# Attention probabilities turned by a product with a diagonal instead of by a transpose

## The chip, the cores and the metric

The kernel runs on one core of a Trainium2 chip. What counts is the time of one execution on the device, in microseconds. A core has five engines that run side by side and wait for each other through semaphores: TensorE (PE: matrix products from SBUF into the eight PSUM banks), VectorE (DVE), ScalarE (ACT), GpSimd (POOL) and SyncE (SP, which starts the DMA transfers here). In the profile, PEld are PE's loads of the stationary operand; they overlap PE's products.

## The reference

A block of two layers over 256 latent tokens and 256 context tokens of width 1024. Each layer has a norm, three token mixers (latent attention with 8 heads, neighborhood attention with 4 heads, a Fourier mix), a gated merge, a second norm and a mixture of 16 experts. The change lies in the two attentions, which do the same thing to a block of scores:

```python
def one_block(qblk):
    s = jnp.einsum('bqhd,bkhd->bhqk', qblk, k, preferred_element_type=jnp.float32) * scale
    p = jax.nn.softmax(s, axis=-1).astype(v.dtype)
    return jnp.einsum('bhqk,bkhd->bqhd', p, v)
```

Latent queries see 512 keys (latent and context), context queries, which there are in layer 0 only, 256 keys. The neighborhood attention adds a bias to the scores of its latent keys. Everything is float32.

## The kernel before, in words

Weights are streamed from HBM in pieces of 1 MB into a ring of five; ACT and DVE split each into a high and a low part (L518, L878), and PE multiplies in three products (L1438 to L1440). Attention is done by items: one head and one kind of query, always 256 queries in two blocks of 128 (`qb`), with `nk` = 4 or 2 blocks of 128 keys. Layer 0 has 24 items: 16 of the latent attention, in the order two of four key blocks, two of two, and so on, then 8 of the neighborhood attention in the same order. Layer 1 has 12, all of four key blocks. That is 24 long items (512 keys) and 12 short ones (256 keys).

The order on each engine is written out by hand, as three loops over the items that run at a distance from each other:

- PE, step i: `scores(i + 2)` (L1682, L1688, for the neighborhood items also a product with the bias, L1693), `turn_probs(i + 1)` (L1707) into banks 4 and 5, `values(i)` (L1723) into bank 6, two items into one result. In layer 0 there is a piece of the conditioning in between at most steps: `turn_rows` (L1523) ahead of the turn, `condition` (L1515) behind the values.
- ACT, step i: `out_high(i - 3)` (L746) for every second item, `turned(i - 2)` (L734, copy of bank 4), `softmax(i)` (L722: the exponential with its row sum).
- DVE, step i: `out_low(i - 3)` (L1137) for every second item, `turned(i - 2)` (L1125, copy of bank 5, long items only), `normalise(i - 1)` (L1109 the reciprocal of a row sum, L1110 the scaling of the probabilities by it), a small piece of the conditioning (L968), `maxima(i)` (L1100, L1101).

`normalise` raises `prob_done` after the second block; PE waits for that in front of each turn. `prob`, `probT` and `smx` have two places, item by item in turn. Elsewhere the kernel has a product with a diagonal too: in the routing of the experts DVE multiplies the identity by a column (L1314, `diag`), and PE multiplies a matrix of ones by it (L1851), six 128x128 products in the program.

Of the kernel before, what the change touches and what calls it, by code (L numbers as in the profile page):

```python
# [6 lines left out]
F32 = mybir.dt.float32  # L7
F32R = mybir.dt.float32r
ALU = mybir.AluOpType
# [3 lines left out]
P = 128  # L13
# [4 lines left out]
T = S_LAT + S_CTX  # L18
# [40 lines left out]
def build(nc, wts, xin, vecs, rope, dft, biases, out):  # L59
    ctx = ExitStack()  # L60
    with ctx:
# [4 lines left out]
        def place(name, shape, dt, off=None):  # L66
            size = 4 * int(np.prod(shape[1:]))
            o = at[0] if off is None else off
            if off is None:
                at[0] += size + (-size) % 32  # L70
            return nc.alloc_sbuf_tensor_at(name, shape, dt, offset=o)
# [11 lines left out]
        sq_at = at[0]  # L83
# [3 lines left out]
        ident = place("ident", [P, P], F32)  # L87
# [9 lines left out]
        smx = place("smx", [P, 4, 8], F32)  # L97
# [7 lines left out]

        q = place("q", [P, HEADS, T], F32, A0)
        lat_hi = place("lat_hi", [P, 3, T], F32R, A0 + 16 * K1)
        lat_lo0 = place("lat_lo0", [P, T], F32R, A0 + 22 * K1)
        lat_lo12 = nc.alloc_sbuf_tensor_at("lat_lo12", [P, 2, T], F32R, offset=sq_at)
        lat_lo = [lat_lo0, lat_lo12[:, 0, :], lat_lo12[:, 1, :]]  # L110
# [7 lines left out]
        prob = place("prob", [P, 2, 2, T], F32, A0 + 76 * K1)  # L118
# [49 lines left out]
        bank = [ctx.enter_context(nc.psum_tensor(f"bank{i}", [P, 512], F32)) for i in range(8)]  # L168
# [5 lines left out]
        full = [sem(f"bank_full{i}") for i in range(8)]  # L174
# [84 lines left out]
        def nth(b, was):  # L259

            return was + 1 - sum(n < was for n in of_chunk[b])
# [602 lines left out]
        def _(dve):  # L864
# [125 lines left out]
            for l in range(DEPTH):  # L990
                nq = T if l == 0 else S_LAT
                L = plan[l]
# [6 lines left out]
                b, was = L["kvlat"][1]  # L999
# [9 lines left out]
                b, was = L["qss"][0]  # L1009
# [15 lines left out]
                b, was = L["kvss"][0]  # L1025
# [10 lines left out]
                for i in range(1, nq // P, 2):  # L1036
                    b, was = L["navu"][i]
                    nc.vector.tensor_copy(u[:, i, :], bank[b][:, CW:2 * CW]).then_inc(uv_done, 1)
                for i in (1, 3):
                    b, was = L["navu"][i]  # L1040
# [40 lines left out]
                b, was = L["vup"][1]  # L1081
                dve.wait_ge(full[b], nth(b, was))
                nc.vector.tensor_copy(v[:, 1, :], bank[b][:]).then_inc(free[b], 1)
                b, was = L["vup"][3]
# [19 lines left out]
                def normalise(i):  # L1104
                    kind, h, q0, k0, nk = its[i]
                    for qb in range(2):

                        dve.wait_ge(exp_done, 2 * (n0 + i) + qb + 1)
                        link(nc.vector.reciprocal(smx[:, i % 2, 6 + qb:7 + qb], smx[:, i % 2, 4 + qb:5 + qb]))  # L1109
                        ins = nc.vector.tensor_scalar(prob[:, i % 2, qb, 0:nk * P], prob[:, i % 2, qb, 0:nk * P],  # L1110
                                                      smx[:, i % 2, 6 + qb:7 + qb], None, ALU.mult)
                    ins.then_inc(prob_done, 1)

                def turned(i):
# [47 lines left out]
                for j in range(N_MERGE):  # L1162
# [4 lines left out]
                    for c in range(2):  # L1167
# [5 lines left out]
                        for a in range(3):  # L1173
# [3 lines left out]
                            b, was = M["br"][3 * c + a]  # L1177
# [12 lines left out]
                for j in range(N_OUT):  # L1190
# [8 lines left out]
                    for c in range(2):  # L1199
                        b, was = L["out"][j][c]  # L1200
                        for st in range(nq // S_LAT):
                            t = slice(st * S_LAT, (st + 1) * S_LAT)
                            ins = nc.vector.scalar_tensor_tensor(
                                out=x[:, 2 * j + c, t], in0=bank[b][:, t], scalar=mod[:, l, 16 + 2 * j + c, st:st + 1],
                                in1=x[:, 2 * j + c, t], op0=ALU.mult, op1=ALU.add)
# [22 lines left out]
                b, was = L["score"][0]  # L1228
# [45 lines left out]
                b, was = L["rank"][0]  # L1274
# [38 lines left out]
                for t in range(nt):  # L1313
                    ins = nc.vector.tensor_scalar(diag[:, t, :], ident[:], slot[:, t:t + 1], None, ALU.mult)  # L1314
# [14 lines left out]
                for kb in range(KB):  # L1329
                    b, was = L["gs"][KB + kb]  # L1330
                    dve.wait_ge(full[b], nth(b, was))
                    nc.vector.tensor_copy(h_lo[:, kb, :], bank[b][:]).then_inc(free[b], 1)
                b, was = L["gsl"][0]
# [46 lines left out]
                for i in range(n_it + 1):  # L1380
                    hs = step_halves(l, i)
                    if i == 1:
                        for kb in range(KB):
                            b, was = L["gx"][2 * kb + 1]
# [33 lines left out]
            b, was = last_norm[1]  # L1418
# [8 lines left out]
        def _(pe):  # L1427
# [105 lines left out]
            for l in range(DEPTH):  # L1533
                nq = T if l == 0 else S_LAT
                L = plan[l]
# [41 lines left out]
                for half in range(4):  # L1577
                    s = s0 + 4 + half // 2
                    pe.wait_ge(lo_done, 2 * s + half % 2 + 1)
                    for i, res in enumerate(L["navu"]):  # L1580
                        b, was = res
# [4 lines left out]
                        for kb in (2 * half, 2 * half + 1):  # L1586
                            wh, wl = wide(s, kb % 4, 0, n, 512)
                            ins = three(bank[b][:, 0:n], h_hi[:, kb, t], h_lo[:, kb, t], wh, wl, kb == 0, kb == KB - 1)
# [108 lines left out]
                def turn_probs(i):  # L1697
                    kind, h, q0, k0, nk = its[i]
                    pe.wait_ge(prob_done, n0 + i + 1)
                    for half in range(nk // 2):  # L1700
                        b, was = L["PT"][i][half]
                        claim((b, was))
                        for a in range(2):
                            kb = 2 * half + a
                            for qb in range(2):
                                o = a * S_LAT + qb * P
                                ins = nc.tensor.transpose(bank[b][:, o:o + P], prob[:, i % 2, qb, kb * P:(kb + 1) * P],  # L1707
                                                          ident[:])
                        ins.then_inc(full[b], 1)

                def values(i):
# [34 lines left out]
                for j in range(N_MERGE):  # L1746
# [4 lines left out]
                    for half in range(2):  # L1751
                        pe.wait_ge(lo_done, 2 * s + half + 1)
                        for c in range(2):
                            for a, (k0, k1) in (((0, (0, 4)),), ((1, (4, 6)), (2, (6, 8))))[half]:
                                b, was = M["br"][3 * c + a]
                                claim((b, was))
                                for kb in range(k0, k1):
                                    wh, wl = wide(s, kb, c * P)
                                    ins = three(bank[b][:, 0:nq], wh, wl, o_sp[:, kb, 0, 0:nq], o_sp[:, kb, 1, 0:nq],
                                                kb == k0, kb == k1 - 1)  # L1760
                        ins.then_inc(w_used, 1)
                    s += 1
                for j in range(N_OUT):
                    for res in L["out"][j]:
                        claim(res)
                    for a in range(2):
                        pe.wait_ge(lo_done, 2 * s + a + 1)

                        for c, (b, was) in enumerate(L["out"][j]):
                            for kb in range(4 * a, 4 * a + 4):  # L1770
# [3 lines left out]
                                ins = three(bank[b][:, 0:nq], wh, wl, m_hi[:, kb, 0:nq], m_lo[:, kb, 0:nq],  # L1774
                                            kb == 0, kb == KB - 1)
# [25 lines left out]
                b, was = L["score"][0]  # L1801
# [264 lines left out]
```

## Time and profile before

| | |
|---|---|
| Median of 3 timed runs | 1409.07 us (1408.21 to 1409.91) |
| The profiled execution | 1407.64 us, span 1405.9 us, mean granted clock 0.958 |
| PE busy | 1295.9 us, 92% of the span |
| DVE busy | 886.5 us, 63% |
| ACT busy | 695.8 us, 49% |
| Chain that ended last, by engine | PE 83%, DVE 11%, ACT 3%, issue 2% |

The span is the time from the first to the last instruction of the profiled execution. A line such as L1707 is the line of the kernel's text; a row `bank<-ident,prob` says which tile is written, then the moving and the stationary operand. The granted clock is that of PE as a share of its full speed, 2.4 GHz: 0.50 is its lower level, 1.2 GHz. Ends of PE's products are modelled and overlap their successors, so the distance between two starts says more than the duration of one.

### The profile page before, as it was taken

To read this page: it belongs to the slowest core of one execution; us is meant where nothing else is said; L and a number is where in the kernel's file an instruction comes from. 1 tells how busy PE (TensorE), PEld (TensorE's weight loads), DVE (VectorE), ACT (ScalarE), POOL (GpSimd) and SP (SyncE) were. 2 spreads that over 40 slices of the span, in tenths; PEclk is the share of its full clock that TensorE was granted. 3 is DMA by queue.
4 is the path that set the end of the run, shared out by engine and by line. 5 is a ranking of instruction groups with operands and counts; after the bars stand their busy time and mean duration, and the time that the engine had idled before them with its cause. 6 is when DMAs were issued, how large, how long until landed. Compare 5 with 4: busy or idle time off the path is not lost.

```text
span 1405.9 us, 18189 instructions
## 1 busy us (share of the span) xinstructions
PE 1295.9 (92%) x6790; PEld 1012.4 (72%) x6790; DVE 886.5 (63%) x1466; ACT 695.8 (49%) x1064; POOL 14.7 (1%) x28
## 2 busy tenths in 40 slices
PE   5999898989999988799999998899989986999996
PEld 4786555558888865688888886785479974788885
DVE  3655534342444245669999887667645656699985
ACT  3433333342332225358887666444343544588863
POOL 0100000000000000000000000100000000000000
PEclk9999999999999998899999999899999997899997
DMA  7722676642233211059999786332025540699980
GB/s 283 294 91 90 240 300 242 254 164 90 90 102 109 90 60 60 3 221 368 368 367 348 286 315 238 122 110 72 1 73 185 179 140 25 229 370 365 372 309 31
DMA packets 38277, 269.00 MB, mean 191 GB/s; under 512 B 4208, under 2 KB 5360, under 8 KB 5936
## 3 DMA queue, kind: packets, MB, share of 16 engines
q1 hardware_dynamic: 37232, 263.39, 51.2%
q0 software_dynamic: 960, 4.46, 0.8%
q8 instruction: 56, 0.92, 0.3%
q14 instruction: 29, 0.24, 0.0%
HBM read 266.78 MB, written 1.05 MB: 191 GB/s over the span
## 4 chain that ended last, share of the span: by engine, by line
PE 83%; DVE 11%; ACT 3%; issue 2%; DMA 0%; DVEq 0%; SPq 0%; ACTq 0%; PEldq 0%
PE bank L1438 20%; PE bank L1439 20%; PE bank L1440 20%; PE bank L1723 4%; PE bank L1515 3%; DVE lo L878 3%; PE bank L1707 2%; PE bank L1836 2%; PE bank L1682 2%; PE bank L1688 1%; PE bank L1924 1%; ACT w_hi L518 1%; PE bank L1795 1%; PE bank L1523 1%; DVE rt L1226 1%
## 5 line engine op out<-in xcount | busy, mean ns | idle before, releaser
L878 DVE TENSOR_TENSOR lo<-raw,w_hi 128x1024 fp32r<-128x1024 f32 x400 | 485.8, 1233 | 198.6 <-ACT w_hi L518 190.9
L518 ACT CAST w_hi<-raw 128x1024 fp32r<-128x1024 f32 x400 | 416.4, 1051 | 227.7 <-PE bank L1440 221.4
L1438 PE MATMUL bank<-h_hi,w_hi 128*128 128x512 f32 (+1 forms) x512 | 178.9, 349 | 14.0 <-DVE h_lo L938 8.8
L1439 PE MATMUL bank<-h_lo,w_hi 128*128 128x512 f32 (+1 forms) x512 | 177.2, 346 | 0.0
L1440 PE MATMUL bank<-h_hi,lo 128*128 128x512 f32 (+1 forms) x512 | 176.8, 345 | 0.0
L1438 PE MATMUL bank<-w_hi,h_hi 128*128 128x512 f32 (+1 forms) x320 | 127.5, 399 | 0.0
L1439 PE MATMUL bank<-lo,h_hi 128*128 128x512 f32 (+1 forms) x320 | 124.5, 389 | 0.0
L1440 PE MATMUL bank<-w_hi,h_lo 128*128 128x512 f32 (+1 forms) x320 | 123.9, 387 | 0.0
L1438 PEld LDWEIGHTS bank<-h_hi,w_hi 128*128 128x128 f32 x512 | 98.1, 192 | 33.2 <-issue 14.2
L1440 PEld LDWEIGHTS bank<-h_hi,lo 128*128 128x128 f32 x512 | 98.1, 192 | 11.7
L1439 PEld LDWEIGHTS bank<-h_lo,w_hi 128*128 128x128 f32 x512 | 98.2, 192 | 11.2
L722 ACT ACTIVATE prob<-bank,smx 128x512 f32<-128x512 f32 (+1 forms) x72 | 44.3, 616 | 92.7 <-DVE smx L1101 88.7
L1438 PE MATMUL bank<-w_hi,hdT_hi 128*128 128x512 f32 x192 | 76.2, 397 | 3.5 <-DVE hdT_lo L1359 3.5
L1440 PE MATMUL bank<-w_hi,hdT_lo 128*128 128x512 f32 x192 | 76.0, 396 | 0.0
L1439 PE MATMUL bank<-lo,hdT_hi 128*128 128x512 f32 x192 | 75.9, 395 | 0.0
L1440 PEld LDWEIGHTS bank<-w_hi,h_lo 128*128 128x128 f32 x320 | 60.8, 190 | 13.0
L1438 PEld LDWEIGHTS bank<-w_hi,h_hi 128*128 128x128 f32 x320 | 60.7, 190 | 11.8
L1439 PEld LDWEIGHTS bank<-lo,h_hi 128*128 128x128 f32 x320 | 60.8, 190 | 11.1
L784 ACT CAST m_hi<-g 128x512 fp32r<-128x512 f32 (+1 forms) x16 | 8.2, 513 | 114.4 <-DVE g L1182 114.4
L1178 DVE TENSOR_TENSOR g<-g,bank 128x512 f32<-128x512 f32 (+1 forms) x48 | 26.5, 553 | 53.2 <-PE bank L1440 48.5
L1438 PE MATMUL bank<-m_hi,w_hi 128*128 128x512 f32 (+1 forms) x128 | 45.2, 353 | 11.2 <-DVE m_lo L1186 11.2
L1707 PE MATMUL bank<-ident,prob 128*128 128x128 f32 x240 | 35.6, 290 | 20.2 <-DVE prob L1110 20.2
(230 smaller groups left out, 2169.7 us busy)
## 6 DMA issues: line engine op xcount, KB each, us to landing
raw<-weights SPq DMA_DIRECT2D x248, 1024.0 KB, 5.0
x<-tokens SPq DMA_DIRECT2D x2, 1024.0 KB, 6.1
nab<-na_bias POOLq DMA_DIRECT2D x2, 1024.0 KB, 8.3
rp<-rope POOLq DMA_DIRECT2D x2, 512.0 KB, 5.4
ft<-dft POOLq DMA_DIRECT2D x2, 512.0 KB, 6.0
out<-x SPq DMA_DIRECT2D x4, 256.0 KB, 2.2
fd<-dft POOLq DMA_DIRECT2D x2, 128.0 KB, 6.4
vec<-vectors SPq DMA_DIRECT2D x1, 176.0 KB, 2.4
```

The lines of the kernel that those rows point to most:

```text
L518: nc.scalar.copy(w_hi[:, g % N_HI, :], raw[:, ring_slot[c], o:o + HALF]).then_inc(hi_done, 1)
L722: nc.scalar.activation(prob[:, i % 2, qb, 0:nk * P], bank[b][:, 0:nk * P], ACT.Exp, bias=smx[:, i % 2, 2 + qb:3 + qb], scale=scale, accum_ ...
L878: nc.vector.tensor_tensor(lo[:, ring_slot[c], o:o + HALF], raw[:, ring_slot[c], o:o + HALF], w_hi[:, g % N_HI, :].bitcast(F32), ALU.subtra ...
L1178: link(nc.vector.tensor_tensor(g3[:, a, c, 0:nq], g3[:, a, c, 0:nq], bank[b][:, 0:nq], ALU.mult))
L1438: nc.tensor.matmul(o, l_hi, r_hi, start=start, stop=False)
L1439: nc.tensor.matmul(o, l_hi, r_lo, start=False, stop=False)
L1440: return nc.tensor.matmul(o, l_lo, r_hi, start=False, stop=stop)
L1515: ins = nc.tensor.matmul(o[32 * j:32 * j + 32, :], cs[:, kb, :], raw[:, ring_slot[p], kb * CW:(kb + 1) * CW], start=(a == 0), stop=(a == 1))
L1682: ins = nc.tensor.matmul(bank[b][:, 0:nk * P], q[:, h, t], k[:, h, k0:k0 + nk * P], start=True, stop=True)
L1707: ins = nc.tensor.transpose(bank[b][:, o:o + P], prob[:, i % 2, qb, kb * P:(kb + 1) * P], ident[:])
L1723: ins = nc.tensor.matmul(bank[b][r:r + 64, 0:S_LAT], vv[:, k0 // P + kb, h * w:(h + 1) * w], probT[:, i % 2, kb, :], start=(kb == 0), stop ...
L1836: ins = nc.tensor.matmul(bank[b][:], h[:, t, kb * P:(kb + 1) * P], perm[:, t, 0:4 * P], start=(t == 0), stop=(t == nt - 1))
```

## The change

The probabilities are no longer scaled. DVE multiplies the identity by the column of reciprocal sums, which gives a 128x128 diagonal `scale_of` (two places, two blocks each, in the memory of `rinv`, which the attention doesn't use otherwise), and PE turns the unscaled probabilities by an ordinary product with that diagonal: the block of probabilities is the stationary operand, the diagonal the moving one, so that the block comes out turned, each column multiplied by its query's reciprocal sum. `prob_done` is now raised when both diagonals are there. Before it overwrites a diagonal, DVE waits until the turn of two items earlier is done.

```diff
--- before.py
+++ after.py
@@ -105,6 +105,7 @@
 
         q = place("q", [P, HEADS, T], F32, A0)
         lat_hi = place("lat_hi", [P, 3, T], F32R, A0 + 16 * K1)
+        scale_of = nc.alloc_sbuf_tensor_at("scale_of", [P, 2, 2, P], F32, offset=sq_at + 4 * 2 * T)
         lat_lo0 = place("lat_lo0", [P, T], F32R, A0 + 22 * K1)
         lat_lo12 = nc.alloc_sbuf_tensor_at("lat_lo12", [P, 2, T], F32R, offset=sq_at)
         lat_lo = [lat_lo0, lat_lo12[:, 0, :], lat_lo12[:, 1, :]]
@@ -1107,8 +1108,11 @@
 
                         dve.wait_ge(exp_done, 2 * (n0 + i) + qb + 1)
                         link(nc.vector.reciprocal(smx[:, i % 2, 6 + qb:7 + qb], smx[:, i % 2, 4 + qb:5 + qb]))
-                        ins = nc.vector.tensor_scalar(prob[:, i % 2, qb, 0:nk * P], prob[:, i % 2, qb, 0:nk * P],
-                                                      smx[:, i % 2, 6 + qb:7 + qb], None, ALU.mult)
+                        if i >= 2 and qb == 0:
+                            for b, was in L["PT"][i - 2]:
+                                dve.wait_ge(full[b], nth(b, was))
+                        ins = nc.vector.tensor_scalar(scale_of[:, i % 2, qb, :], ident[:], smx[:, i % 2, 6 + qb:7 + qb], None,
+                                                      ALU.mult)
                     ins.then_inc(prob_done, 1)
 
                 def turned(i):
@@ -1704,8 +1708,8 @@
                             kb = 2 * half + a
                             for qb in range(2):
                                 o = a * S_LAT + qb * P
-                                ins = nc.tensor.transpose(bank[b][:, o:o + P], prob[:, i % 2, qb, kb * P:(kb + 1) * P],
-                                                          ident[:])
+                                ins = nc.tensor.matmul(bank[b][:, o:o + P], prob[:, i % 2, qb, kb * P:(kb + 1) * P],
+                                                       scale_of[:, i % 2, qb, :], start=True, stop=True)
                         ins.then_inc(full[b], 1)
 
                 def values(i):
```

No instruction changes its place; some are replaced. In the changed kernel the lines behind the diff's second part stand one to four lower. First DVE in layer 0, before the change, around the scaling of a short item (L1137 the low part of a head output, L1109 and L1110 reciprocal and scaling):

```order
L1137 TENSOR_TENSOR o_sp<-bank,o_sp 128x256 [waits ohi_done]
L1109 RECIPROCAL smx<-smx 128x1 [waits pta_done,exp_done]
L1110 TENSOR_SCALAR prob<-prob,smx 128x256 [waits chain]
L1109 RECIPROCAL smx<-smx 128x1 [waits exp_done]
L1110 TENSOR_SCALAR prob<-prob,smx 128x256 [waits chain]
L968 TENSOR_TENSOR mod<-bank,vec 128x4 [waits ada_turned]
```

The same place with the change:

```order
L1141 TENSOR_TENSOR o_sp<-bank,o_sp 128x256 [waits ohi_done]
L1110 RECIPROCAL smx<-smx 128x1 [waits pta_done,exp_done]
L1114 TENSOR_SCALAR scale_of<-ident,smx 128x128 [waits bank_full5,bank_full4,chain]
L1110 RECIPROCAL smx<-smx 128x1 [waits exp_done]
L1114 TENSOR_SCALAR scale_of<-ident,smx 128x128 [waits chain]
L969 TENSOR_TENSOR mod<-bank,vec 128x4 [waits ada_turned]
```

The two scalings have become two products of the identity with a column, and the first waits for banks 4 and 5 as well. On PE, the first turns of layer 0 before (L1682 are scores, L1707 the turn of a long item, eight blocks):

```order
L1682 MATMUL bank<-k,q 128x512 [waits bank_free7,bank_free1,bank_free3]
L1707 MATMUL bank<-ident,prob 128x128 [waits bank_free4,prob_done]
L1707 MATMUL bank<-ident,prob 128x128 x3
L1707 MATMUL bank<-ident,prob 128x128 [waits bank_free5]
L1707 MATMUL bank<-ident,prob 128x128 x3
L1682 MATMUL bank<-k,q 128x256 [waits bank_free7,bank_free0]
L1682 MATMUL bank<-k,q 128x256 [waits bank_free7,bank_free0,bank_free1]
```

and with the change:

```order
L1686 MATMUL bank<-k,q 128x512 [waits bank_free7,bank_free1,bank_free3]
L1711 MATMUL bank<-scale_of,prob 128x128 [waits bank_free4,prob_done]
L1711 MATMUL bank<-scale_of,prob 128x128 x3
L1711 MATMUL bank<-scale_of,prob 128x128 [waits bank_free5]
L1711 MATMUL bank<-scale_of,prob 128x128 x3
L1686 MATMUL bank<-k,q 128x256 [waits bank_free7,bank_free0]
L1686 MATMUL bank<-k,q 128x256 [waits bank_free7,bank_free0,bank_free1]
```

The eight blocks stand at the same place with the same waits; the moving operand is the diagonal, and the instruction is an ordinary product.

## Rows read from the trace of the kernel before

**Rows 1.** The page: busy time and share of each engine; the chain by engine.

```profile
PE 1295.9 (92%) x6790; PEld 1012.4 (72%) x6790; DVE 886.5 (63%) x1466; ACT 695.8 (49%) x1064; POOL 14.7 (1%) x28
...
PE 83%; DVE 11%; ACT 3%; issue 2%; DMA 0%; DVEq 0%; SPq 0%; ACTq 0%; PEldq 0%
```

**Rows 2.** Windows: stretch, us; busy time (instructions) by engine; granted clock; DMA share; GB/s.

```profile
144.00:238.00 94.00, 85.37 (x737) 54.60 (x738) 40.29 (x145) 33.55 (x88) 0.00 (x0) 1.00 0.72 269
238.00:310.00 72.00, 63.77 (x446) 37.63 (x446) 28.50 (x96) 26.50 (x61) 0.00 (x0) 0.91 0.62 234
962.00:1034.00 72.00, 63.19 (x257) 33.55 (x255) 46.72 (x117) 30.19 (x70) 0.00 (x0) 0.98 0.04 15
```

**Rows 3.** Waits of PE: us in total, times, longest us.

```profile
PE bank L1707 <- DVE prob L1110: 20.2, 14, 3.0
```

**Rows 4.** Groups by line and shape, PE: busy us, mean ns; idle before.

```profile
L1707 PE MATMUL bank<-ident,prob 128*128 128x128 f32 x240 | 35.6, 290 | 20.2 <-DVE prob L1110 20.2
...
L1851 PE MATMUL bank<-diag,ones 128*128 128x128 f32 x12 | 1.8, 288 | 0.0
```

**Rows 5.** Groups by line and shape, DVE.

```profile
L1110 DVE TENSOR_SCALAR prob<-prob,smx 128x512 f32<-128x512 f32 x48 | 23.3, 486 | 1.7
...
L1110 DVE TENSOR_SCALAR prob<-prob,smx 128x256 f32<-128x256 f32 x24 | 8.5, 353 | 0.8
...
L1314 DVE TENSOR_SCALAR diag<-ident,slot 128x128 f32<-128x128 f32 x6 | 1.3, 280 | 0.0
```

**Rows 6.** Timeline of PE, layer 1: start us, us from first to last; idle before.

```profile
974.73 1.04 PE L1707 MATMUL bank<-ident,prob 128*128 128x128 f32 x8
975.70 1.94 PE L1723 MATMUL bank<-probT,v 128*64 128x256 f32 x8
...
980.67 1.09 PE L1707 MATMUL bank<-ident,prob 128*128 128x128 f32 x8 [0.78 <-DVE prob L1110]
```

**Rows 7.** The chain that ended last, layer 1: start us, us, what.

```profile
974.89 0.87 PE bank L1707 x8
975.77 1.89 PE bank L1723 x8
```

**Rows 8.** Timeline around the broadcast L1851, layer 0.

```profile
592.41 1.14 PE L1851 MATMUL bank<-diag,ones 128*128 128x128 f32 x8
...
593.31 0.48 PE L1438 MATMUL bank<-w_hi,h_hi 128*128 128x512 f32 x1
```

**Rows 9.** Timeline of layer 1, DVE rows.

```profile
967.86 0.68 DVE L1125 COPY probT<-bank 128x512 f32<-128x512 f32 x1
...
978.51 0.68 DVE L1125 COPY probT<-bank 128x512 f32<-128x512 f32 x1
...
980.13 0.49 DVE L1110 TENSOR_SCALAR prob<-prob,smx 128x512 f32<-128x512 f32 x1
```

**Rows 10.** Timeline of PE, attention of layer 0.

```profile
171.98 1.09 PE L1707 MATMUL bank<-ident,prob 128*128 128x128 f32 x8 [1.72 <-DVE prob L1110]
...
213.69 0.66 PE L1707 MATMUL bank<-ident,prob 128*128 128x128 f32 x4
...
218.83 1.09 PE L1707 MATMUL bank<-ident,prob 128*128 128x128 f32 x8 [1.56 <-DVE prob L1110]
...
257.18 1.97 PE L1707 MATMUL bank<-ident,prob 128*128 128x128 f32 x8 [1.41 <-DVE prob L1110]
259.07 3.68 PE L1723 MATMUL bank<-probT,nav 128*64 128x256 f32 x8
...
292.73 2.57 PE L1723 MATMUL bank<-probT,nav 128*64 128x256 f32 x8
...
303.77 0.67 PE L1707 MATMUL bank<-ident,prob 128*128 128x128 f32 x4 [2.20 <-DVE prob L1110]
```

**Rows 11.** Windows around two waits of layer 0 (columns as in rows 2).

```profile
257.00:259.00 2.00, 1.82 (x8) 1.57 (x8) 1.23 (x7) 1.01 (x4) 0.00 (x0) 0.50 1.01 365
...
290.80:292.70 1.90, 1.87 (x8) 1.57 (x8) 1.08 (x6) 1.06 (x4) 0.00 (x0) 0.50 1.02 431
```

## The prediction

> **What bounds the kernel now.** I read the busy shares first: PE is busy 92% of the span and DVE 63%, and the chain that ended last is 83% PE [rows 1]. A share is an average, so I then cut out the two attention stages, the only places the change touches: layer 0 from about 136 to 310 us, in two windows from 144 us on, and layer 1 from 962 to 1034. PE is busy 85.4 of 94 us, 63.8 of 72 and 63.2 of 72; DVE has more than a third of each stretch free [rows 2]. The list of waits then says what DVE costs PE: in front of the turning line L1707, PE waits 14 times for the scaled probabilities of L1110, 20.2 us in all [rows 3]. There are 36 items, hence 36 turns; at 22 of them PE comes later than DVE. So a microsecond added to PE is paid nearly everywhere, one taken from DVE is earned at 14 places at most.
>
> **What is removed and added on DVE.** L1110 goes: 48 scalings of 512 columns at 486 ns and 24 of 256 at 353. In their place stand 72 multiplications of the 128x128 identity by a column. That very shape is in the trace, L1314: identity times a column, 280 ns [rows 5]. An item has two of them in a row, so the way from the row sums to "probabilities ready" is shorter by 2 x 206 = 0.41 us for an item with 512 keys (24 items) and by 2 x 73 = 0.15 us with 256 keys (12 items). DVE work falls by 24 x 0.41 + 12 x 0.15 = 11.6 us.
>
> The new wait (the diagonal of item i must not overwrite what the turn of item i-2 reads) costs nothing: just ahead of it in DVE's queue stands the copy of item i-1's turned probabilities, or for short items a wait for ACT's copy of them, and both come later than the turn of item i-2. If it did block, DVE's next maxima, and with them ACT's exponentials, would stand behind it.
>
> **What is added on PE.** The transpose is one instruction: L1707 counts 240, and 24 items x 8 blocks + 12 x 4 is 240. A product of two f32 operands is two instructions: the broadcast L1851 forms 6 products of 128x128 by its code (4 blocks of 128 tokens in layer 0, 2 in layer 1) and has 12 instructions in the trace [rows 4]. What counts is the distance from start to start, not the 270 to 390 ns of one instruction, which overlap. Eight transposes take the line from 974.73 to 975.70, 0.97 us to the first product of values [rows 6]; the chain gives their net pace as 0.87/8 = 109 ns [rows 7]. Eight instructions of L1851 run from 592.41 to 593.31, 0.90/8 = 112 ns [rows 8]. So one transpose is 109 ns and one product 2 x 112 = 225 ns: 116 ns more each, 0.93 us more for a long item, 0.46 for a short one, and 240 x 0.116 = 27.8 us in all.
>
> The bounds of that price: below, 0 if the product were to run as one instruction; above, the product of 256 columns, whose eight instructions start at 975.70 and whose two per product take 0.47 us by the chain (1.89/8 = 236 ns each) [rows 6, 7]. I take L1851: same width, same types, same engine.
>
> The Trainium skill ("TensorE: Matmul & The Clock Gate", Terms) says that the transpose mode is 4x faster for FP32. By that rule a product would take 4 x 109 = 436 ns and the sum would grow by 78 us instead of 27.8; the trace's own 128-column product disagrees, with 225.
>
> **What of it lies beside other work.** (1) At nine of the 14 waits, all of long items, the chain that PE waits for starts at the end of the product of values (or of a conditioning product) of two turns earlier. In layer 1: values end, ACT copies the head output, DVE takes its low part and copies the turned probabilities (978.51), then come reciprocal and scaling twice (the last from 980.13 to 980.62) [rows 9], then PE at 980.67 [rows 6]. The turn of the item before stands ahead of that product of values in PE's order, so its extra time doesn't hide in the wait; it shifts the start of the chain too. The wait itself only gets shorter, by 0.41: PE sat idle 0.78 us by the row [rows 6], more than that, so all of it is earned. The other seven are alike (1.72 us of idleness at 171.98, 1.41 at 257.18) [rows 10]. Eight places, 8 x 0.41 = 3.3 us; the ninth is under (3).
> (2) At each layer's start, two waits. The first turn starts 0.2 us earlier (only the second scaling counts, the first stands before ACT's second sum). It then takes 16 instructions instead of 8, ends about 0.7 us later, and DVE's copy of it, which in before starts at 967.86 right after the maxima [rows 9], starts about 0.3 us later; the second item's chain gives 0.41 back. So the second turn starts about 0.1 us earlier although the first grew by 0.93: twice 0.93 hidden and twice 0.06 earned, 2.0 us.
> (3) At 218.83 [rows 10] the chain comes from DVE's maxima through ACT's exponentials, and a short turn at 213.69 stands beside it on PE, not ahead of it. That turn grows by 0.46 inside PE's 1.56 us of idleness, and the scalings give 0.41: 0.9 us.
> (4) At 303.77, a short item with 2.20 us of wait [rows 10]: 0.15 us.
> I assume no saving at the other 22 turns: DVE and ACT are early there already, and a longer turn makes them earlier still.
>
> **The sum.** 27.8 - 3.3 - 2.0 - 0.9 - 0.15 = +21.5 us. The profiled execution took 1407.64 (span 1405.9 and 1.7 around it), so 1429.1 for its like; the median of the three timed runs is 1.4 us above it, so 1430.5.
>
> **The clock is the unknown term.** After some of the long waits the granted clock is at its lower level, 1.2 GHz: 0.50 from 257 to 259 and from 290.8 to 292.7 [rows 11]; ahead of both PE had been idle. There eight transposes took 1.97 us where they took 1.09 at 171.98, and the values 3.68 and 2.57 [rows 10] instead of 1.94 [rows 6]. Over the stages the grant is 0.91 from 238 to 310 and 0.98 in layer 1 [rows 2]: 0.09 x 72 + 0.02 x 72 = 7.9 us of clock, of which PE, busy 0.88 of the time, felt about 7. If all of that goes, the sum is 14.5. If the drops stay, each long turn inside one pays its 0.93 twice (two places, +1.9), and one new drop like that at 291 costs about 1.5 (0.88 on the transposes, 0.63 on the values), two of them 3: up to +5. I take 0, since the waits only shrink, by about a third. The Trainium skill's same page, Part 4, says that the full clock "doesn't engage for transpose-mode"; from 144 to 238 us, with 84 transposes by the code, the granted clock is 1.00 [rows 2], so the trace doesn't bear that out as it stands; by that rule the drops would go with the transposes, which is rival 1.
>
> **The rivals.**
> 1. The drops in clock go, since PE is idle for less and turns with products: 1430.5 - 7 = 1423.5. For it: every drop follows a wait. Against: the waits remain.
> 2. New drops, or the old ones around longer turns: +5, 1435.5. For it: the stage has the same gaps at other times.
> 3. The waits swallow more: were all 20.2 us of waiting filled with the added work, +27.8 - 20.2 = 7.6, that is 1416.7. Against: the chains start behind the lengthened turns.
> 4. The other side: a product with a diagonal runs as a single instruction at the transpose's 109 ns. Then PE pays nothing, 9 x 0.41 + 4 x 0.06 + 0.15 = 4.1 us are earned, and the time is 1405.0. It decides from a price per product of 17 ns above the transpose (4.1 us over 240) downward. For it: PE's line has the same shapes in and out. Against: every f32 product in the trace is doubled [rows 4].
> 5. Four passes, 436 ns each: 240 x 0.327 = 78.5, less about 9 for what then hides in the six places of (1) to (3) and the DVE savings: 1478.
>
> **How the numbers follow.** Forecast 1430.5: 0.57. Rival 1: 0.20; rival 2: 0.12; rival 3: 0.05; rival 4: 0.03; rival 5: 0.03. The range should leave out rivals 4 and 5 and most of 3, and take in the spread of rivals 1 and 2 with 2 us for runs: 1420 to 1438. Within 0.2% is 2.8 us, about what a measurement of this kernel can tell from no change. Only rival 4 lies on the faster side, and 4.1 us is just beyond it: faster 0.02, same 0.02, slower 0.96.
>
> **What would show it.** 480 instructions on the turning line, start to start 112 ns, hence 1.9 us from the first instruction of a long turn to the next line where it was 0.97; DVE's new line at 280 ns x 72; PE's wait for it down from 20.2 to about 14 us at the same 14 places; layer 1's attention longer by 12 x 0.93 - 0.93 - 3 x 0.41 - 0.06 = 8.9 us and layer 0's by 12.6; nothing else longer. I am wrong if the turn's pace is not 112 ns, if PE no longer waits there at all, or if the stages outside attention change.

## The result, and the profile after

The changed kernel takes 1433.71 us (median of 4 runs, 1432.54 to 1435.61) against 1408.71 for the kernel before (4 runs): 25.0 us more, ratio 1.0177 (95% interval 1.016 to 1.0195). Forecast were 1430.5 and +21.5. The profiled execution took 1434.54 us, span 1432.6, which is 26.7 us more span than before.

The page of the changed kernel, busy shares and chain, answers to [rows 1]:

```profile
PE 1326.2 (93%) x7030; PEld 1047.0 (73%) x7030; DVE 875.4 (61%) x1466; ACT 695.9 (49%) x1064; POOL 14.7 (1%) x28
...
PE 84%; DVE 11%; ACT 3%; issue 2%; DMA 0%; DVEq 0%; SPq 0%; ACTq 0%; PEldq 0%
```

PE has 240 more instructions and 30.3 us more to do, DVE 11.1 us less; the chain is PE's to a point more. The groups by line and shape put PE's part into one line (columns as in [rows 4]):

```profile
L1711 PE MATMUL bank<-scale_of,prob 128*128 128x128 f32 x480 | 67.3, 296 | 14.1 <-DVE scale_of L1114 14.0
```

and DVE's into another, as in [rows 5]:

```profile
L1114 DVE TENSOR_SCALAR scale_of<-ident,smx 128x128 f32<-128x128 f32 x72 | 20.6, 286 | 2.5
```

480 instructions where there were 240, and 286 ns for the diagonal where 280 was expected. PE's wait for DVE, as in [rows 3]:

```profile
PE bank L1711 <- DVE scale_of L1114: 14.0, 13, 2.6
```

Timeline of PE in layer 1, as in [rows 6]:

```profile
992.77 1.95 PE L1711 MATMUL bank<-scale_of,prob 128*128 128x128 f32 x16
994.64 1.94 PE L1727 MATMUL bank<-probT,v 128*64 128x256 f32 x8
...
999.22 2.05 PE L1711 MATMUL bank<-scale_of,prob 128*128 128x128 f32 x16 [0.35 <-DVE scale_of L1114]
...
1052.43 2.05 PE L1711 MATMUL bank<-scale_of,prob 128*128 128x128 f32 x16 [2.63 <-DVE scale_of L1114]
```

A long turn of 16 instructions takes 1.87 us to the next line (992.77 to 994.64) where eight transposes took 0.97. Within the turn the instructions start 112 ns apart, as forecast: the row lasts 1.95 us, its last instruction about 0.28 of them, and the other 1.67 are 15 distances. The step from the last one to the next line is longer, 205 ns (202 behind the transposes), so 1.87/16 is not the pace. The wait at 999.22, which answers to the one at 980.67, is 0.35 us where it was 0.78. In layer 0, as in [rows 10]:

```profile
174.25 3.68 PE L1711 MATMUL bank<-scale_of,prob 128*128 128x128 f32 x16 [1.20 <-DVE scale_of L1114]
177.87 1.94 PE L1727 MATMUL bank<-probT,v 128*64 128x256 f32 x8
...
213.60 1.14 PE L1711 MATMUL bank<-scale_of,prob 128*128 128x128 f32 x8
214.66 1.94 PE L1727 MATMUL bank<-probT,v 128*64 128x256 f32 x8
...
226.35 2.05 PE L1711 MATMUL bank<-scale_of,prob 128*128 128x128 f32 x16 [0.74 <-DVE scale_of L1114]
...
234.69 2.83 PE L1711 MATMUL bank<-scale_of,prob 128*128 128x128 f32 x16 [1.20 <-DVE scale_of L1114]
...
269.39 3.35 PE L1711 MATMUL bank<-scale_of,prob 128*128 128x128 f32 x16 [1.01 <-DVE scale_of L1114]
...
304.27 3.56 PE L1711 MATMUL bank<-scale_of,prob 128*128 128x128 f32 x16 [1.01 <-DVE scale_of L1114]
```

A short turn takes 1.06 us (213.60 to 214.66) where it took 0.56 to 0.59. Four long turns, at 174.25, 234.69, 269.39 and 304.27, ran partly or wholly at the lower clock and took 2.83 to 3.68 us instead of 2.05. The windows (columns as in [rows 2]) show the grant in the first of these and over the two attention stages:

```profile
174.30:177.70 3.40, 3.40 (x16) 3.40 (x16) 1.01 (x5) 1.13 (x4) 0.00 (x0) 0.50 0.81 323
136.00:324.70 188.70, 172.35 (x1345) 115.52 (x1344) 69.40 (x259) 63.34 (x158) 0.00 (x0) 0.96 0.61 229
979.00:1058.90 79.90, 72.77 (x353) 44.86 (x352) 42.19 (x117) 30.63 (x70) 0.00 (x0) 1.00 0.04 14
```

To see where the time lies I use the starts of the first scores and of the first product of the merge in either layer, and from there the length of each stage. Timeline of PE, the kernel before:

```profile
136.00 3.59 PE L1682 MATMUL bank<-k,q 128*128 128x512 f32 x8
...
309.47 0.47 PE L1438 MATMUL bank<-h_hi,w_hi 128*128 128x512 f32 x1 [2.31 <-DVE o_sp L1137]
...
962.00 3.60 PE L1682 MATMUL bank<-k,q 128*128 128x512 f32 x8
...
1034.23 0.36 PE L1438 MATMUL bank<-h_hi,w_hi 128*128 128x256 f32 x1 [1.42 <-DVE o_sp L1137]
```

and the changed kernel:

```profile
135.99 3.59 PE L1686 MATMUL bank<-k,q 128*128 128x512 f32 x8
...
324.73 0.77 PE L1442 MATMUL bank<-h_hi,w_hi 128*128 128x512 f32 x1 [3.21 <-DVE o_sp L1141]
...
979.02 3.60 PE L1686 MATMUL bank<-k,q 128*128 128x512 f32 x8
...
1058.91 0.36 PE L1442 MATMUL bank<-h_hi,w_hi 128*128 128x256 f32 x1 [1.63 <-DVE o_sp L1141]
```

| us | attention, layer 0 | attention, layer 1 | both | all the rest of the span |
|---|---|---|---|---|
| before | 173.47 | 72.23 | 245.70 | 1160.2 |
| changed | 188.74 | 79.89 | 268.63 | 1164.0 |
| difference | +15.27 | +7.66 | +22.93 | +3.8 |

So 22.9 of the 26.7 us lie in attention; 3.8 lie where no instruction was changed.

### The profile page after: what moved, and what is told of

Same layout as the page of the kernel before. It is cut to its first block, busy times and chain, and to the rows that moved or that the text cites. A ratio compares the mean times of both kernels' runs of the same rounds, so it can differ in the third digit from the quotient of the medians.

```text
span 1432.6 us, 18701 instructions
## 1 busy us (share of the span) xinstructions
PE 1326.2 (93%) x7030; PEld 1047.0 (73%) x7030; DVE 875.4 (61%) x1466; ACT 695.9 (49%) x1064; POOL 14.7 (1%) x28
## 4 chain that ended last, share of the span: by engine, by line
PE 84%; DVE 11%; ACT 3%; issue 2%; DMA 0%; DVEq 0%; SPq 0%; ACTq 0%; PEldq 0%
PE bank L1442 20%; PE bank L1443 19%; PE bank L1444 19%; PE bank L1711 4%; PE bank L1727 4%; PE bank L1519 3%; DVE lo L879 3%; PE bank L1840 2%; PE bank L1686 1%; PE bank L1692 1%; ACT w_hi L519 1%; PE bank L1928 1%; PE bank L1799 1%; PE bank L1527 1%; DVE rt L1230 1%
## 5 line engine op out<-in xcount | busy, mean ns | idle before, releaser
L1442 PEld LDWEIGHTS bank<-h_hi,w_hi 128*128 128x128 f32 x512 | 98.4, 192 | 34.3 <-issue 15.3
L1711 PE MATMUL bank<-scale_of,prob 128*128 128x128 f32 x480 | 67.3, 296 | 14.1 <-DVE scale_of L1114 14.0
L1711 PEld LDWEIGHTS bank<-scale_of,prob 128*128 128x128 f32 x480 | 61.9, 206 | 22.4 <-DVE scale_of L1114 20.8
```

The lines of the kernel that those rows point to most:

```text
L1442: nc.tensor.matmul(o, l_hi, r_hi, start=start, stop=False)
L1711: ins = nc.tensor.matmul(bank[b][:, o:o + P], prob[:, i % 2, qb, kb * P:(kb + 1) * P], scale_of[:, i % 2, qb, :], start=True, stop=True)
```

## The experiments

Theory A is that of the prediction: the price is PE's second instruction per block, and DVE's shorter chain earns a few microseconds back. Every whole-run ratio is to the kernel before as run beside it; stage lengths are read from each run's trace as above.

| run | ratio (95% interval) | attention, both layers | against before |
|---|---|---|---|
| changed kernel | 1.0177 (1.016 to 1.0195) | 268.6 | +22.9 |
| e1: diagonals on DVE, transpose on PE | 0.9975 (0.9961 to 0.9989) | 239.9 | -5.8 |
| e2: scaling on DVE, product on PE | 1.0184 (1.0165 to 1.0203) | 273.9 | +28.2 |
| e3: changed, one-pass type | 1.0003 (0.999 to 1.0017) | 246.0 | +0.3 |
| e4: before, low part later | 0.9879 (0.986 to 0.9897) | 228.4 | -17.3 |
| e5: half of the change | 1.0094 (1.0077 to 1.011) | 254.3 | +8.6 |
| e6: before, waits filled | 0.9977 (0.9965 to 0.999) | 240.4 | -5.3 |
| e7: changed, low part later | 1.0079 (1.0062 to 1.0096) | 253.1 | +7.4 |
| e8: one-pass type, low part later | 0.9907 (0.9891 to 0.9923) | 227.9 | -17.8 |

**e1, DVE's half of the change alone.**

```diff
-ins = nc.tensor.matmul(bank[b][:, o:o + P], prob[...], scale_of[:, i % 2, qb, :], start=True, stop=True)
+ins = nc.tensor.transpose(bank[b][:, o:o + P], prob[...], ident[:])
```

> The changed kernel, but PE turns by the transpose with the identity as before; DVE still makes the diagonals and PE still waits for them. The division by the row sums is left out. Theory A (the price is PE's 240 extra instructions, DVE's saving is worth about 4 us): 240 instructions on the turning line, 1404.6 us, 1402 to 1407. Rival B (the loss comes from DVE's side: the new wait for the turn of two items earlier, or the diagonal's place): stays near the changed kernel, 1425 to 1434.

Measured: 1408.41 us against 1410.59, 2.2 us faster; 5.8 us less in the attention stages. PE's waits in its trace:

```profile
PE bank L1711 <- DVE scale_of L1114: 13.6, 12, 2.6
```

Rival B falls: with the diagonals, the new wait and the diagonal's place all in it, the kernel is not slower. The size of the gain is between half (whole run) and one and a half (stages) of the 4 us expected. Of the 5.8 us in the stages 2.6 lie in layer 1, twice what the shorter waits give there by the forecast: this trace has no stretch at the lower clock in that stage, and the kernel before has one of 3.4 us.

**e2, PE's half alone.**

```diff
-ins = nc.tensor.transpose(bank[b][:, o:o + P], prob[...], ident[:])
+ins = nc.tensor.matmul(bank[b][:, o:o + P], prob[...], ident[:], start=True, stop=True)
```

> The kernel before, with DVE scaling the probabilities as before, but PE turns by an ordinary f32 product with the identity. Theory A: 480 instructions, 16 in about 1.9 us; 24 x 0.90 + 12 x 0.49 = 27.5 us, less about 2.3 hidden at the two starts and at the item without conditioning, so 1433.9, and 2 to 4 us slower than the changed kernel, which has the shorter DVE chain: 1433 to 1438. Rival B: 1408.7, no change.

Measured: 1436.22 against 1410.59, 25.6 us slower, and 28.2 us in the stages of its one trace, which is that of the longest of five runs (1441.01). Its turning line, by form:

```profile
L1707 PE MATMUL bank<-ident,prob 128*128 128x128 f32 x480 | 67.3, 295 | 19.0 <-DVE prob L1110 19.0
```

The whole loss of the change is here, with DVE untouched. In the stages the two halves add up to within 0.5 us: the product costs 28.2 us with DVE's scaling (e2 less before) and 28.7 with the diagonals (changed less e1); the diagonals earn 5.8 with the transpose and 5.3 with the product. By the ratios of the whole runs the diagonals earn less, 3.5 us with the transpose (0.9975) and 1.0 with the product (1.0184 less 1.0177, within the noise).

**e3, the product in one pass.**

```diff
-scale_of = nc.alloc_sbuf_tensor_at("scale_of", [P, 2, 2, P], F32, ...)
-prob = place("prob", [P, 2, 2, T], F32, ...)
+scale_of = nc.alloc_sbuf_tensor_at("scale_of", [P, 2, 2, P], F32R, ...)
+prob = place("prob", [P, 2, 2, T], F32R, ...)
```

> The changed kernel with probabilities and diagonals held in the type that PE multiplies in one pass (as the weights are); this rounds the probabilities. Theory A (what counts is the number of passes, not that the product is an ordinary one): 240 instructions, at most the transpose's 109 ns each, 1403 to 1406. Rival C (an ordinary product costs more than a transpose whatever its type, or the writes in that type are slower on ACT and DVE): 1412 to 1434.

Measured: 1411.42 against 1410.59, no change; neither range was met. The form shows one instruction per block again:

```profile
L1711 PE MATMUL bank<-scale_of,prob 128*128 128x128 f32 x240 | 37.8, 299 | 15.4 <-DVE scale_of L1114 13.6 <-ACTq L738 1.8
```

So the price of the product is its second instruction, and layer 1 is 1.8 us shorter than before (70.44). Rival C falls: the exponential takes 687 ns in either type and the diagonal 287 instead of 286, and the instructions start 112 ns apart, 3 ns more than transposes. That is also the distance of the two-instruction product, so theory A's count of passes is better put as a count of instructions. The kernel before has rows to show it, products of 8 columns and one-pass products of 256 columns, both at the full clock:

```profile
589.85 2.71 PE L1844 MATMUL bank<-g,perm 128*128 128x8 f32 x23
592.41 1.14 PE L1851 MATMUL bank<-diag,ones 128*128 128x128 f32 x8
...
1035.85 0.28 PE L1439 MATMUL bank<-h_lo,w_hi 128*128 128x256 f32 x1
1035.97 0.28 PE L1440 MATMUL bank<-h_hi,lo 128*128 128x256 f32 x1
```

Columns are those of the moving operand. The 23 instructions of 8 columns start 111 ns apart on average (589.85 to 592.41), the ones of 256 columns 120 ns: an instruction costs nearly the same in these rows, whatever it moves. Each brings its own 128x128 stationary block; whether the load of that block sets the distance is not shown by any run. What spoiled the gain in e3 is layer 0 (175.55): by the trace's clock records 24.4 us of it are at the lower level, 13.7 in the kernel before. The timeline of PE after one of its waits there:

```profile
171.33 1.83 PE L1711 MATMUL bank<-scale_of,prob 128*128 128x128 f32 x8 [1.21 <-DVE scale_of L1114]
173.08 3.68 PE L1727 MATMUL bank<-probT,v 128*64 128x256 f32 x8
```

Eight one-pass products in 1.75 us and the values in 3.68 are both the lower level. That the clock was low for longer with one-pass products is seen in this one trace; why is not settled.

**e4, the order on DVE.** The wait that DVE's saving shortens is itself made by DVE's order: the low part of the head output stands ahead of the scaling that PE waits for.

```diff
 for i in range(len(its) + 3):
-    if i >= 3:
-        out_low(i - 3)
     if 2 <= i < len(its) + 2:
         turned(i - 2)
     if 1 <= i <= len(its):
         normalise(i - 1)
+    if i >= 3:
+        out_low(i - 3)
```

> The kernel before with one move in DVE's order: the low part of the head output behind the scaling of the next item instead of ahead of it. Theory A (at the long waits PE waits for a chain that begins at the end of the values product and comes to DVE through that low part): the five long waits of layer 0 (1.72, 1.61, 1.61, 1.41, 1.41) and two of layer 1 (0.78 each) go, 9.3 us: 1399.4; with the drops of the clock behind them gone too, down to 1395. Rival D (the waits come from the maxima and the exponentials, so the order of the low part doesn't matter): 1408.7, or slower if bank 6 comes free late.

Measured: 1394.26 against 1410.59, 16.3 us faster. Its list of waits:

```profile
PE bank L1707 <- DVE prob L1110: 7.9, 6, 2.2
```

and its PE in layer 1, around a turn that waited in before:

```profile
977.48 1.94 PE L1723 MATMUL bank<-probT,v 128*64 128x256 f32 x8
979.72 1.95 PE L1682 MATMUL bank<-k,q 128*128 128x512 f32 x4 [0.30 <-PE bank L1723]
981.51 1.04 PE L1707 MATMUL bank<-ident,prob 128*128 128x128 f32 x8
```

Of 14 waits 6 are left, and of the eight others the five and two named are gone; the last turn of layer 1, which waited 3.0 us, now waits 1.2, put down to ACT. The turn at 981.51 answers to the one that waited at 991.33 in before; it follows the scores at once. The saving is more than the 9.3 us of listed waits, and a little more than the 13.7 with the clock: the last turn of layer 1 waits 1.9 us less too, and the listed idle time starts at a modelled end, so it can be less than the whole gap (this part is argued). In layer 0 only 3.4 us are left at the lower clock.

**e5, half of the change.**

```diff
-ins = nc.vector.tensor_scalar(scale_of[:, i % 2, qb, :], ident[:], smx[...], None, ALU.mult)
+if qb == 0:
+    nc.vector.tensor_scalar(prob[:, i % 2, qb, 0:nk * P], prob[:, i % 2, qb, 0:nk * P], smx[...], None, ALU.mult)
+else:
+    ins = nc.vector.tensor_scalar(scale_of[:, i % 2, qb, :], ident[:], smx[...], None, ALU.mult)
...
-ins = nc.tensor.matmul(bank[b][:, o:o + P], prob[...], scale_of[:, i % 2, qb, :], start=True, stop=True)
+if qb == 0:
+    ins = nc.tensor.transpose(bank[b][:, o:o + P], prob[...], ident[:])
+else:
+    ins = nc.tensor.matmul(bank[b][:, o:o + P], prob[...], scale_of[:, i % 2, qb, :], start=True, stop=True)
```

> Half of the change: of each item's two blocks of queries the first is scaled on DVE and turned by the transpose, the second goes by the diagonal and the product. Theory A (price per product, no other cost): 360 instructions on the turning line, half of the extra time on PE (0.45 us a long item, 0.25 a short one: 13.9 us, less about 1 hidden) and half of DVE's saving (2 to 3 us): about 10 to 12 us above the kernel before, ratio 1.007 to 1.0085. Rival E (a cost of changing between the two kinds on PE): above 1.010.

Measured: 1421.71 against 1409.55, 12.2 us, ratio 1.0094; 8.6 us in the stages of the one trace. The ratio lies between what A and E named, and its interval reaches into both. By the stages half of the change costs less than half of 22.9, but that trace is of the shortest of six runs (1417.44). So nothing calls for a cost of switching between the two kinds, and the whole runs don't exclude one of a few microseconds.

**e6, PE kept busy in the waits.**

```diff
+n_fill = {(0, 5): 6, (0, 9): 6, (0, 13): 6, (0, 17): 6, (0, 21): 6, (0, 23): 5, (1, 11): 7}.get((l, i), 0)
+if n_fill:
+    claim(L["PT"][i][0])
+    for _ in range(n_fill):
+        nc.tensor.matmul(bank[4][:, 0:P], ones[:], ident[:], start=True, stop=True)
 pe.wait_ge(prob_done, n0 + i + 1)
```

> The kernel before, with products of a matrix of ones and the identity that nobody reads put into PE's long waits: six in five waits of layer 0 (6 x 0.225 = 1.35 us, less than each wait), five and seven in the last wait of either layer. Theory F (the drops of the clock in attention come from PE standing idle there): the low stretches in the two attention stages (13.7 and 3.4 us) go, and with them 6 to 7 us of time. Rival G (they don't hang on these waits, or the fillers delay the turns): no change or up to 3 us slower.

Measured: 1406.93 against 1409.55, 2.6 us faster; 5.3 us in the stages. Timeline of PE, layer 0:

```profile
169.69 0.95 PE L1523 MATMUL bank<-pick,rows 128*128 128x2 f32 x8
170.50 1.58 PE L1703 MATMUL bank<-ident,ones 128*128 128x128 f32 x12
172.36 1.09 PE L1712 MATMUL bank<-ident,prob 128*128 128x128 f32 x8 [0.27 <-DVE prob L1110]
173.38 1.94 PE L1728 MATMUL bank<-probT,v 128*64 128x256 f32 x8
```

Products that nobody reads stand where PE waited 1.72 us [rows 10], and the turn and the values behind them run at full speed. By the clock records, 0.8 us of layer 0's attention and none of layer 1's is at the lower level, against 13.7 and 3.4. So the drops do follow PE's standing idle there (theory F), and rival G falls: filling these waits was faster than standing in them. Half of what the stages gain is missing in the whole run, and all of it in this trace, whose 1407.64 us are those of the trace before: outside attention it is 5.3 us longer.

**e7 and e8, the move together with the change and with the one-pass type.** Their edits are those of e4 on the changed kernel and on e3.

> The changed kernel with the move of the low part in DVE's order (as in the run that moved it alone, 16.3 us faster than before). Theory A: PE then waits for DVE at hardly any turn, so DVE's shorter chain earns nothing but the two starts; the whole price shows, 27.5 less 2 to 3: 25 us above that run, 9 us above the kernel before, ratio 1.005 to 1.0075. Rival H (DVE's saving still shortens the path by some 5 us): ratio 1.003 or less.

> The moved low part together with diagonals and probabilities in the one-pass type (this rounds the probabilities). Theory A: PE's turns at about 105 ns a block instead of 109 and DVE shorter where it no longer matters: within 2 us of the run that only moved the low part, ratio 0.986 to 0.989. Rival I (one-pass products leave the clock lower, as they did without the move, 24.4 us of the first attention stage at the lower level): 3 us or more above that run, ratio 0.990 or more.

Measured: e7 1421.06 and e8 1395.95, both against 1409.55. The waits of e7:

```profile
PE bank L1711 <- DVE scale_of L1114: 5.0, 5, 2.1
```

With most of the waits gone the change costs 24.7 us in the stages (e7 less e4), as A says; the whole runs say 28 (ratios 1.0079 and 0.9879), and e7's ratio lies just above A's range, well above H's. e8's ratio, 0.9907, is in rival I's range, but its mechanism is not in the trace: layer 0's attention takes 161.07 us (161.00 in e4) with 3.4 us at the lower level in both, and the stages are level with e4's. What e8 has more in the whole run lies outside attention or between chips, and stays open. The 105 ns per block in its expectation is 0.84 us over eight from the chain; by the starts it is 112, as in e3. Once PE hardly waits, the diagonals with a single instruction per block gain 0.5 us in the stages (227.9 against 228.4). Of the versions that keep float32, e4 is the fastest and beats both kernels.

**e9 to e12, both kernels again.** No edit: are the 3.8 us outside attention the change's?

> The kernel before, unchanged, for a second trace. In the first pair of traces the changed kernel is 3.8 us longer outside the two attention stages. Theory P (where the clock's low stretches fall outside attention differs from execution to execution, whatever the kernel): outside attention this run takes anything from 1160 to 1168 us, attention itself 245 to 247. Rival Q (the change itself lengthens the stages behind it): again about 1160.

> The changed kernel, unchanged, for a second trace. Theory P: outside attention 1160 to 1168 us, no closer to 1164 than the kernel before is, attention 267 to 270. Rival Q: some 4 us above the kernel before outside attention.

> The kernel before once more, as a third trace: the same expectations as for its second one. Its distance to the second says how much of 3.8 us two executions of one kernel differ by outside attention.

> The changed kernel once more, as a third trace: Theory P, within the spread of the others outside attention; Rival Q, above every run of the kernel before.

| span, us | attention | up to layer 0's and between the attentions | behind layer 1's | whole execution |
|---|---|---|---|---|
| before, first to third | 245.7, 246.0, 245.7 | 788.5, 794.4, 787.7 | 371.7, 371.4, 371.6 | 1407.64, 1413.48, 1406.75 |
| changed, first to third | 268.6, 266.8, 268.8 | 790.3, 789.4, 790.8 | 373.7, 373.8, 373.8 | 1434.54, 1431.76, 1435.45 |

Neither theory holds as it was put. Up to layer 1's attention, outside the stages, there is nothing but spread (787.7 to 794.4 for one kernel). Behind it the changed kernel is 2.1 us longer in all three traces, and each kernel agrees with itself within 0.3. It is neither the product nor the diagonal: e1, with transposes, has 373.7 there, and e6, the kernel before with fillers in attention alone, has 373.5, while e5, with half of the products and the diagonals, has 371.8. What differs is where the low stretches fall. Two of them, one at the last weight products of the merge and one at the first products of the routing of the experts (L1795), before (columns as in [rows 2]):

```profile
1133.70:1140.50 6.80, 3.77 (x17) 3.77 (x18) 4.16 (x9) 2.83 (x4) 0.00 (x0) 0.50 0.01 2
1161.00:1167.90 6.90, 4.81 (x11) 1.84 (x12) 4.21 (x11) 4.78 (x10) 0.00 (x0) 0.51 0.13 53
```

and the same two in the changed kernel:

```profile
1160.80:1167.60 6.80, 5.86 (x27) 5.86 (x28) 2.98 (x6) 3.87 (x5) 0.00 (x0) 0.50 0.12 17
...
1188.10:1194.90 6.80, 5.59 (x15) 1.89 (x14) 3.51 (x8) 3.63 (x8) 0.00 (x0) 0.50 0.01 2
```

and in e6:

```profile
1134.20:1141.00 6.80, 6.08 (x28) 6.08 (x29) 3.02 (x5) 3.87 (x5) 0.00 (x0) 0.50 0.14 34
1161.50:1168.30 6.80, 5.60 (x14) 1.95 (x14) 3.51 (x8) 3.63 (x8) 0.00 (x0) 0.50 0.00 0
```

The kernel before has 8.6 us of PE work in these two (3.77 and 4.81), the changed one 11.5 (5.86 and 5.59), all at half speed; e6 has 11.7 and e5 8.2. So the 2.1 us come when the stages ahead end at another time and the low stretches cover other work; a kernel that keeps the transpose pays them too. No run shifts the program and changes nothing else.

## Why the prediction was right, and which terms were off

Direction, mechanism and range held; the size was 3.5 us short. In the pair of traces the growth is 5.2 us above the forecast of 21.5: 1.4 in attention, about half of it PE's price, and 3.8 outside.

- *PE's price.* Forecast 112 ns per instruction and 27.8 us. The pace is 112 ns. To the next line, at full clock, a long turn is 0.91 to 0.96 us longer (0.94 on average) and a short one 0.48 to 0.51 (0.50): 24 x 0.94 + 12 x 0.50 = 28.6. e2, which pays part of its turns beside waits and others at the lower clock, measures 28.2 in the stages. The row that carried it was the broadcast of the routing: same shape, same types, another place in the program.
- *DVE's part.* Forecast 0.41 us at eight waits, and they are shorter by about that: 0.78 to 0.35, 1.72 to 1.20, 1.41 to 1.01. The list fell from 20.2 to 14.0 us, as expected, at 13 places instead of 14. All DVE savings together, forecast as 4 us, are 5.3 to 5.8 in the stages, changes of the clock included, and 1.0 to 3.5 by the whole runs.
- *What hides.* At 226.35 the wait is 0.74 where it was 1.56, 0.82 for a forecast of 0.87. At the layer starts the second turn comes at 144.07 and 987.09, 8.1 us behind the first scores where it came 8.0 behind: the first turn's growth is hidden, as forecast, and the 0.1 us of gain is not there.
- *The clock.* Taken as 0, between -7 and +5. In layer 1 the low stretch of before is gone in two of three traces and the stage is 7.7 us longer instead of 8.9; in the second trace of the changed kernel it is there and the stage 9.1 longer. In layer 0 the first trace has 13.9 us at the lower level, the second 6.8, and the stage is 188.7 and 185.4, 15.3 and 12.0 above before, around the forecast of 12.6; the third is like the first. So rivals 1 and 2 are both seen in executions of one kernel, and neither is the rule. That the two stages of the first trace come to 22.9 together, so near 21.5, is in part luck: one is 2.7 us over its forecast, the other 1.2 under. That transposes keep the clock down (the Trainium skill, "TensorE: Matmul & The Clock Gate", Part 4) isn't borne out: products stand in the low stretches as transposes did (17.1 us of layer 0's attention in e2, 13.7 before), and transposes ran at a grant of 1.00 [rows 2].
- *The step that failed*: "nothing else longer". Behind layer 1's attention 2.1 us came on top, with the low stretches over other work. The forecast took the clock as 0 in attention and gave it no term outside.
- *The other rivals.* A single instruction (4): 480 were issued. Four passes (5): a block costs 2.1 transposes (224 ns to 109), not 4. The figure of the Trainium skill ("TensorE: Matmul & The Clock Gate", Terms), a transpose mode 4x faster for FP32, doesn't hold for this kernel's 128-column blocks. Waits that swallow the work (3): 14.0 us of waiting remained, and the stages still grew by 22.9.

## What to carry to other kernels

Price an operation that moves to the bound engine from a row of the same shape and type, in instructions and in start-to-start distance: an f32 product was two instructions where a transpose was one, and 240 blocks of that outweighed every nanosecond saved on an engine with slack. Ask which chain a wait begins with before making its last link faster: 0.41 us off the link at eight waits earned 1 to 6 us, depending on how it is measured, and taking the head output's low part out of the chain by moving one call earned 16. Where the clock follows idleness, compare several traces before explaining two or three microseconds in a stage that nobody touched.

## What the runs showed of the hardware

- From start to start a 128x128 block turned costs 109 ns as a transpose, 112 + 112 as an f32 product (two instructions), and 112 as a one-pass product (e3). Instructions of 8 columns start 111 ns apart too (L1844 before), so narrow products are paid by the instruction.
- 42 products without a reader in seven waits took the low clock of the two attention stages from 17.1 to 0.8 us in the trace and made the kernel before 2.6 us faster.
- Executions of one and the same kernel differ by 6.4 us outside attention (1159.4 to 1165.8 in the three traces of before), with the low stretches of the clock: 98.1 us of them outside attention in the shortest, 110.2 in the longest, by the clock records.
